# Expert loop of a hybrid decoder layer: tokens gathered for two experts at once in exact float32r parts, expert weights loaded in runs of 8 KB

## The chip, the core and the metric

The kernel runs on one core of a Trainium2 chip. The metric is the device time of one execution in microseconds (us). The core's engines are named as in the profile: PE (TensorE matmul; PEld is its weight load), DVE (VectorE), ACT (ScalarE), POOL (GpSimd) and SP (SyncE, which here only issues transfers; SPq is its queue).

## The reference, cut to what matters

512 tokens of width 1024 go through one decoder layer. The first sub-layer (dilated and stick-breaking attention) ends in x1 = x + gate1 * (...). The change bears on the second one:

```python
u = rms_norm(x1, g_norm_ffn) * (1 + scale2) + shift2           # [512, 1024]
# a group (of 4) and two of its 8 experts are picked for each token
for e in range(32):                                            # 32 experts, 1024 -> 512 -> 1024
    xc = u[tokens of e]
    y  = (silu(xc @ w_g[e]) * (xc @ w_u[e])) @ w_d[e]
    out[tokens of e] += weight * y
out = x1 + gate2 * out
```

Everything is float32. Each expert's weights are 3 * 1024 * 512 * 4 bytes = 6.29 MB, and all 32 experts are computed, each on up to CAP = 64 tokens at a time (more rounds would follow if an expert had more; with these inputs none does).

## The kernel before

There is no scheduler: each engine's program is written out by hand, and semaphores order them. The attention part runs to about 412 us. From there to 480 us the output projection (`split_product`, float32r high and low parts) makes x1 tile by tile in `xs`, and x1's transposes and the router's `logits` follow tile by tile. DVE then works through the router (a chain of small operations after `lg_ps`) and writes `RE`, the rank of each token in each expert.

The expert loop starts there. For expert e, in PE's order:

- `gate_up(e)` (L982): 8 steps of K = 128, each as two 64-column halves of the array, float32, into PSUM bank 2.
- `gather(e+1)` (L959): a one-hot matrix `hot` (tokens by 64 slots, DVE L1671) times the normalised tokens `xn`, in float32: the tokens of the next expert, by slot.
- `transpose_h(e)` (L990), which waits for DVE's `h`; then `transpose_x(e+1)` (L969), which waits for ACT's copy `xe` of the gathered tokens (L1278).
- `down(e)` (L1000): 4 steps in two halves, after DVE has copied the transposed h (L1803).

Meanwhile ACT takes `exp(-gate)` (`sig`, L1282), and DVE makes h from it in four operations (L1795, L1797, L1799, L1801), later the modulated transposed tokens `xeT` (L1773, L1783) and the weighted output `ye` (L1811), which POOL scatters to `y_rows` (L569). DVE's `one_hot(e+1)` stands right behind L1811.

SP loads the weights into three buffers. The load of expert e + 3 is issued in pieces as expert e frees its buffer (`refill`): half of gate and up after `gu_ps`, the other half after the same half of expert e + 2 has landed, down after `dn_ps`. Gate and up lie in HBM as rows of 512 floats, down as rows of 1024:

```python
src = w[0, bass.ds(e, 1), rows].rearrange("e (k p) n -> p (e k) n", p=P)     # runs of 2 KB
src = w_expert_down[0, bass.ds(e, 1)].rearrange("e (k p) n -> p (e k) n", p=P)  # runs of 4 KB
```

After the last expert SP loads `y_rows` back (in runs of 8 KB), DVE adds the two outputs of each token to x1 (L1858, L1859), and SP stores the result.

Earlier, during the projections, PE transposes the modulation rows three times (`mod_columns(r)`, L605) so that they stand as columns `cols`; the columns of rounds 1 and 2 are those of the second norm.

## Time and profile before

| | |
|---|---|
| time, median of 3 runs | 1013.75 us (1013.54 to 1014.18) |
| profiled execution: its own time, its span | 1013.75 us, 1011.9 us |
| PE busy | 924.4 us (91%) |
| DVE busy | 468.7 us (46%) |
| ACT, POOL busy | 193.4 us (19%), 125.2 us (12%) |
| moved by DMA | 271.01 MB, of which the SP queue 264.41 MB in 112116 packets |
| mean granted TensorE clock | 0.970 of full speed |

Busy time of an engine is a sum over the whole span; it does not say which wait ends last in a stage. "Idle before <-X" in a row is the time in which that engine stood still just before the instruction, and what released it. PE's rows give a matmul's start and a modelled end, so the distance between two starts is the safer reading. A float32 matmul shows as two records on PE.

### The profile page before, as it was taken

How to read it: one execution, taken by the hardware profiler on the slowest of the kernel's cores; microseconds unless marked ns; L12 is line 12 of the kernel's file. 1: busy time of each engine (PE TensorE's matmuls, PEld its weight loads, DVE VectorE, ACT ScalarE, POOL GpSimd, SP SyncE). 2: the span in 40 equal slices, each digit the busy share in tenths (PEclk: the TensorE clock that was granted, in tenths of full speed). 3: DMA queues.
4: the chain of work that ended last, by engine and by line, in shares of the span. 5: the costliest groups of instructions: out<-in, count | busy, mean ns of one | idle time of the engine just before them, and what ended most of it. 6: DMA issues, size and time to landing. Idle time of an engine off the chain costs nothing.

```text
span 1011.9 us, 11514 instructions
## 1 busy us (share of the span) xinstructions
PE 924.4 (91%) x4335; PEld 497.7 (49%) x4335; DVE 468.7 (46%) x762; ACT 193.4 (19%) x327; POOL 125.2 (12%) x159
## 2 busy tenths in 40 slices
PE   3699999988989999699899999999999999999980
PEld 2266789977776665388433333333333333333330
DVE  2432555367687666523643343343343343343334
ACT  3432333333335332202100000000000000000000
POOL 1000222004223122600000000000000000000000
PEclk9799999998999999799999999999999999999996
DMA  9886672202050204623799999999999999999976
GB/s 347 289 284 229 220 245 84 84 1 95 22 156 27 84 1 166 248 100 124 281 380 396 392 397 393 395 395 394 397 393 396 392 397 393 395 395 396 396 277 257
DMA packets 116278, 271.01 MB, mean 268 GB/s; under 512 B 8565, under 2 KB 20869, under 8 KB 112661
## 3 DMA queue, kind: packets, MB, share of 16 engines
q1 hardware_dynamic: 112116, 264.41, 70.5%
q0 software_dynamic: 2944, 5.29, 1.5%
q10 hardware_dynamic: 1184, 0.87, 0.3%
q8 instruction: 22, 0.36, 0.1%
q14 instruction: 12, 0.09, 0.0%
HBM read 263.70 MB, written 11.03 MB: 272 GB/s over the span
## 4 chain that ended last, share of the span: by engine, by line
DMA 41%; PE 41%; SPq 6%; DVE 5%; issue 4%; ACT 3%; DVEq 0%; POOLq 0%; POOL 0%; ACTq 0%
DMA arena<-in_w_expert_up 38%; PE ps L639 23%; SPq L407 4%; PE ps L982 3%; PE ps L595 2%; PE ps L791 2%; SPq L362 2%; PE ps L1000 1%; PE ps L959 1%; PE ps L816 1%; DMA arena<-in_w_ada 1%; DMA arena<-y_rows 1%; ACT xn L1173 1%; PE ps L800 1%; PE ps L745 1%
## 5 line engine op out<-in xcount | busy, mean ns | idle before, releaser
L982 PE MATMUL ps<-arena,hT 128*64 128x512 f32 x1024 | 225.7, 592 | 3.5 <-DMA arena<-in_w_expert_up 1.9
L982 PEld LDWEIGHTS ps<-arena,hT 128*64 128x64 f32 x1024 | 73.7, 137 | 149.6 <-issue 145.1
L1000 PE MATMUL ps<-arena,hT 128*64 128x512 f32 x512 | 116.9, 598 | 0.6 <-issue 0.6
L959 PE MATMUL ps<-xn,hT 128*64 128x512 f32 x512 | 115.4, 592 | 0.9 <-DVE hT L1671 0.9
L639 PE MATMUL ps<-slot_r,xs_r 128*128 128x512 f32 x320 | 106.1, 404 | 0.5 <-issue 0.5
L639 PE MATMUL ps<-xs_r,slot_r 128*128 128x512 f32 x320 | 103.7, 406 | 3.0 <-DVE hT_r L1376 2.9
L1795 DVE TENSOR_SCALAR hT<-hT 128x256 f32<-128x256 f32 x32 | 9.4, 294 | 191.4 <-ACT hT L1282 191.4
L639 PE MATMUL ps<-slot_r,hT_r 128*128 128x512 f32 x224 | 88.6, 395 | 0.0
L639 PEld LDWEIGHTS ps<-slot_r,xs_r 128*128 128x128 f32 x320 | 77.1, 261 | 10.6 <-ACT arena L1147 2.5
L1282 ACT ACTIVATE hT<-ps 128x256 f32<-128x256 f32 x32 | 12.3, 384 | 359.2 <-PE ps L982 359.2
L959 PEld LDWEIGHTS ps<-xn,hT 128*64 128x64 f32 x512 | 36.6, 137 | 73.1 <-issue 72.0
L639 PEld LDWEIGHTS ps<-xs_r,slot_r 128*128 128x128 f32 x320 | 60.1, 194 | 19.9 <-issue 5.9
L566 POOL COPY idx<-small 128x1 int32 (+1 forms) x32 | 6.5, 203 | 506.8 <-DVE hT L1811 506.8
L1000 PEld LDWEIGHTS ps<-arena,hT 128*64 128x64 f32 x512 | 34.1, 136 | 60.6 <-issue 60.6
L639 PE MATMUL ps<-hT_r,slot_r 128*128 128x512 f32 x160 | 63.7, 398 | 0.0
L530 POOL TENSOR_TENSOR slot_r<-arena,slot_r 128x2048 fp32r<-128x2048 f32 x10 | 46.8, 4682 | 92.3 <-ACT slot_r L1100 92.2
L1811 DVE SCALAR_TENSOR_TENSOR hT<-ps,wcol,modr 128x512 f32<-128x512 f32 x32 | 24.0, 751 | 72.6 <-PE ps L1000 72.6
L639 PEld LDWEIGHTS ps<-slot_r,hT_r 128*128 128x128 f32 x224 | 54.5, 243 | 4.7
L1797 DVE RECIPROCAL hT<-hT 128x256 f32<-128x256 f32 x32 | 56.1, 1753 | 1.1
L1349 DVE TENSOR_TENSOR slot_r<-arena,slot_r 128x2048 fp32r<-128x2048 f32 x14 | 32.1, 2290 | 51.9 <-ACT slot_r L1100 51.9
L1544 DVE RECIPROCAL arena<-arena 128x512 f32<-128x512 f32 x16 | 53.6, 3353 | 0.6
L1100 ACT ACTIVATE slot_r<-arena 128x2048 fp32r<-128x2048 f32 x24 | 45.5, 1904 | 6.1 <-DMA arena<-in_w_in 4.4
(261 smaller groups left out, 963.5 us busy)
## 6 DMA issues: line engine op xcount, KB each, us to landing
arena<-in_w_expert_gate SPq DMA_DIRECT2D x64, 1024.0 KB, 13.2
arena<-in_w_expert_up SPq DMA_DIRECT2D x64, 1024.0 KB, 14.6
arena<-in_w_expert_down SPq DMA_DIRECT2D x32, 2048.0 KB, 17.0
xn<-in_w_ada SPq DMA_DIRECT2D x16, 1024.0 KB, 5.0
arena<-in_w_in SPq DMA_DIRECT2D x12, 1024.0 KB, 7.8
arena<-in_w_ada SPq DMA_DIRECT2D x8, 1024.0 KB, 14.3
arena<-in_w_branch_gate SPq DMA_DIRECT2D x4, 2048.0 KB, 8.4
xs<-in_x SPq DMA_DIRECT2D x8, 512.0 KB, 8.5
```

The source lines that it names most:

```text
L362: sp.dma_start(ada_piece(k), ada_rows[:, k, 0:2048]).then_inc(ada_in[k], 16)
L407: sp.dma_start(w_gu(b)[:, g, ks], src).then_inc(gu_in[b][kh], 16)
L530: pool.tensor_tensor(w_half(w_lo(j), j, half), w_half(w_raw(j), j, half), w_half(w_hi(j), j, half).bitcast(F32), ALU.subtract).then_inc(wl ...
L639: mm = pe.matmul(out_ps, lhsT, rhs, start=(k == 0 and i == 0), stop=(k == KC - 1 and i == 2))
L959: mm = pe.matmul(ps[64 * h:64 * h + 64, 0, :], hot[:, hb, t, :], xn[:, t, h * CH:(h + 1) * CH], start=(t == 0), stop=(t == NT - 1), skip_g ...
L982: mm = pe.matmul(ps[64 * h:64 * h + 64, 2, :], xeT[:, k % 4, k // 4, :], w_gu(b)[:, :, k, 256 * h:256 * h + 256], start=(k == 0), stop=(k ...
L1000: mm = pe.matmul(ps[64 * h:64 * h + 64, 4, :], hhT[:, f % 2, 64 * (f // 2):64 * (f // 2) + 64], w_dn(b)[:, f, h * CH:(h + 1) * CH], start= ...
L1100: act.activation(w_half(w_hi(j), j, half), w_half(w_raw(j), j, half), ACT.Copy).then_inc(whi_ok, 1)
L1349: dve.tensor_tensor(w_half(w_lo(j), j, half), w_half(w_raw(j), j, half), w_half(w_hi(j), j, half).bitcast(F32), ALU.subtract).then_inc(wlo ...
L1544: dve.reciprocal(gT[:, f, :], gT[:, f, :]).then_inc(gate_ok, 1)
L1797: dve.reciprocal(tden, tden).then_inc(moe_dve, 1)
L1811: dve.scalar_tensor_tensor(out=ye[:, hb, :], in0=ps[:, 4, :], scalar=wcol[:, 0:1], in1=gate2h, op0=ALU.mult, op1=ALU.mult).then_inc(y_ok, 1)
```

## The change

What it does, by place:

- **Gather for a pair.** `one_hot` is written once for two experts (128 slots, full width of the array), in float32r. The gather runs in float32r: x1 is split exactly into a high part `xs_r` (ACT) and a low part `xn_r` (POOL, high subtracted), and each of the four token tiles is multiplied twice. A `gather(g, half)` makes 512 of the 1024 columns for both experts of a pair; one such half is done per expert, two experts ahead. `transpose_x` now stands ahead of `transpose_h`.
- **The norm's factor per slot.** x1 is no longer scaled ahead of the gather. `rstd`, also split into two parts, is gathered by four matmuls of two columns (`rstd_by_slot`, once per pair), added up by DVE (`keep_rstd`, once per pair), and applied in ACT's copy `xe`.
- **Weights in runs of 8 KB.** The 1024 input channels are dealt to partitions as (p k) where they were (k p), so that gate and up come as 8 KB runs, and down too. So x1, the router's weights and the columns `cols` take that order as well: DVE writes x1 permuted into `xn` (strided reads of PSUM and SBUF), and before the last expert's h it puts x1 = high + low back in order (`x1n`, four operations of 1024 columns).
- **Columns through HBM.** The last two `mod_columns` are gone; POOL writes the rows to HBM and reads them back as columns (`columns(r)`, ahead of its rope work of units 8 and 17).
- One buffer each for `ye`, `idx` and the one-hot where there were two; h is made in place.

```diff
-            def gather(e, hb):
-                pe.wait_ge(hot_ok, e + 1)
-                if not later(e):
-                    pe.wait_ge(xn2_ok, NT)
-                if later(e):
-                    pe.wait_ge(xe_ok, e)
+            def rstd_by_slot(q):
+                pe.wait_ge(hot_ok, q + 1)
+                if later(q):
+                    pe.wait_ge(sr_ok, q)
+                else:
+                    pe.wait_ge(lo1_ok, NT + 1)
                 for t in range(NT):
-                    for h in range(2):
-                        mm = pe.matmul(ps[64 * h:64 * h + 64, 0, :], hot[:, hb, t, :],
-                                       xn[:, t, h * CH:(h + 1) * CH], start=(t == 0), stop=(t == NT - 1),
-                                       skip_group_check=True)
+                    mm = pe.matmul(ps[:, 3, 256:258], hot_r[:, t, :], rstd_r[:, t, :], start=(t == 0),
+                                   stop=(t == NT - 1), skip_group_check=True)
+                mm.then_inc(sr_ps, 1)
+            def gather(g, half):
...
+                for t in range(NT):
+                    for part in (xs_r, xn_r):
+                        mm = pe.matmul(ps[:, 6 * half, :], hot_r[:, t, :], part[:, t, half * CH:(half + 1) * CH],
+                                       start=(t == 0 and part is xs_r), stop=(t == NT - 1 and part is xn_r))
                 mm.then_inc(gx_ps, 1)
...
-            def expert(e, b, hb, loads, more=True):
-                gate_up(e, b, loads)
+            def expert(e, b, loads, xb, j, pair, more=True):
+                gate_up(e, b, loads, xb, j)
                 if not later(e):
                     slot_tables(0)
                 if more:
-                    gather(e + 1, 1 - hb)
+                    if j == 0:
+                        rstd_by_slot(pair + 1)
+                    gather(e + 2, j)
+                    transpose_x(e + 2)
                 else:
                     keep_clock(3)
                 transpose_h(e)
-                if more:
-                    transpose_x(e + 1)
                 down(e, b, loads)
...
+            for t in range(NT):
+                pool.wait_ge(hi1_ok, t + 1)
+                pool.wait_ge(x1t_ps, t + 1)
+                pool.tensor_tensor(xn_r[:, t, :], xn[:, t, :], xs_r[:, t, :].bitcast(F32), ALU.subtract
+                                   ).then_inc(lo1_ok, 1)
...
-                    src = w[0, bass.ds(e, 1), rows].rearrange("e (k p) n -> p (e k) n", p=P)
-                    sp.dma_start(w_gu(b)[:, g, ks], src).then_inc(gu_in[b][kh], 16)
+                    src = w[0, bass.ds(e, 1)].rearrange("e (p k) n -> p (e k n)", k=KC)[:, run]
+                    sp.dma_start(w_gu(b)[:, g, ks].rearrange("p k n -> p (k n)"), src).then_inc(gu_in[b][kh], 16)
...
-                src = w_expert_down[0, bass.ds(e, 1)].rearrange("e (k p) n -> p (e k) n", p=P)
-                sp.dma_start(w_dn(b), src).then_inc(dn_in[b], 16)
+                src = w_expert_down[0, bass.ds(e, 1)].rearrange("e (h p k) n -> p (e h) (k n)", h=2, k=2)
+                sp.dma_start(w_dn(b).rearrange("p (h k) n -> p h (k n)", h=2), src).then_inc(dn_in[b], 16)
```

On PE, one expert of the loop before (arena holds the weights, hT the small tiles):

```order
L982 MATMUL ps<-arena,hT 64x512 x16
L959 MATMUL ps<-xn,hT 64x512 x8
L990 MATMUL ps<-ident,hT 128x128 x2
L969 MATMUL ps<-ident,hT 128x128 x4
L1000 MATMUL ps<-arena,hT 64x512 x8
```

and the first expert of a pair in the changed kernel, whose lines are its own (L987 is `rstd_by_slot`, L1000 the gather, L1009 `transpose_x`, L1031 `transpose_h`, L1041 `down`):

```order
L1023 MATMUL ps<-arena,hT 64x512 x16
L987 MATMUL ps<-rstd_r,hT_r 128x2 x4
L1000 MATMUL ps<-xs_r,hT_r 128x512
L1000 MATMUL ps<-xn_r,hT_r 128x512
...
L1009 MATMUL ps<-ident,hT 128x128 x4
L1031 MATMUL ps<-ident,hT 128x128 x2
L1041 MATMUL ps<-arena,hT 64x512 x8
```

The gather is eight full-width matmuls behind the four small ones, and the two transposes have changed places; the second expert of a pair is the same without L987.

On DVE, the start of the loop before. L1671 is `one_hot(1)`, L1753 to L1757 the first of eight slot tables, L1760 and L1761 their result, L1792 to L1801 expert 0's h:

```order
L1783 TENSOR_TENSOR hT<-hT,cols 128x512
L1671 TENSOR_TENSOR hT<-crep,small 128x256
L1753 TENSOR_SCALAR small<-crep,trig 128x128
...
L1761 TENSOR_SCALAR small<-ps,crep 128x32
L1792 COPY wcol<-small 128x1
L1795 TENSOR_SCALAR hT<-hT 128x256
L1797 RECIPROCAL hT<-hT 128x256
```

and the same place in the changed kernel (L1726 is `one_hot` of the second pair, L1734 `keep_rstd`):

```order
L1823 TENSOR_SCALAR small<-ps,crep 128x32
L1726 TENSOR_TENSOR hT_r<-crep,small 128x512
L1848 COPY wcol<-small 128x1
L1734 TENSOR_REDUCE slot_rstd<-ps 128x1
L1853 TENSOR_SCALAR hT<-hT 128x256
L1855 RECIPROCAL hT<-hT 128x256
```

The one-hot has moved from ahead of the slot tables to behind them, and `keep_rstd` stands between `wcol` and the first operation of h; in the loop it stands there for the first expert of each pair.

## Rows read from the trace of the kernel before

**Rows 1.** The page, the chain that ended last by line.
```profile
DMA arena<-in_w_expert_up 38%; PE ps L639 23%; SPq L407 4%; PE ps L982 3%; PE ps L595 2%; PE ps L791 2%; SPq L362 2%; PE ps L1000 1%; PE ps L959 1%; PE ps L816 1%; DMA arena<-in_w_ada 1%; DMA arena<-y_rows 1%; ACT xn L1173 1%; PE ps L800 1%
```

**Rows 2.** Stretches: length, busy of PE, PEld, DVE, ACT, POOL, then clock, DMA share, GB/s.
```profile
552.00:960.00 408.00, 400.10 (x1872) 136.86 (x1870) 157.31 (x269) 26.12 (x53) 31.97 (x54) 1.00 1.04 395
998.00:1002.00 4.00, 0.00 (x0) 0.00 (x0) 3.93 (x4) 0.00 (x0) 0.00 (x0) 0.50 1.01 426
```

**Rows 3.** Timeline of PE alone, gate_up of experts 0, 1, 30 and 31: start, us.
```profile
496.10 7.09 PE L982 MATMUL ps<-arena,hT 128*64 128x512 f32 x32 [1.67 <-DVE hT L1783]
513.47 7.04 PE L982 MATMUL ps<-arena,hT 128*64 128x512 f32 x32
...
955.37 3.60 PE L982 MATMUL ps<-arena,hT 128*64 128x512 f32 x16
...
976.30 3.65 PE L982 MATMUL ps<-arena,hT 128*64 128x512 f32 x16 [1.02 <-DMA arena<-in_w_expert_up]
```

**Rows 4.** Timeline of all engines, one expert of the loop.
```profile
559.18 7.04 PE L982 MATMUL ps<-arena,hT 128*64 128x512 f32 x32
...
566.05 3.60 PE L959 MATMUL ps<-xn,hT 128*64 128x512 f32 x16
...
566.26 0.38 ACT L1282 ACTIVATE hT<-ps 128x256 f32<-128x256 f32 x1 [11.21 <-PE ps L982]
...
566.68 0.30 DVE L1795 TENSOR_SCALAR hT<-hT 128x256 f32<-128x256 f32 x1 [6.13 <-ACT hT L1282]
...
569.25 0.42 DVE L1801 TENSOR_TENSOR hT<-hT,ps 128x256 f32<-128x256 f32 x1
...
569.73 0.44 PE L990 MATMUL ps<-ident,hT 128*128 128x128 f32 x2
...
570.93 3.65 PE L1000 MATMUL ps<-arena,hT 128*64 128x512 f32 x16
```

**Rows 5.** Timeline of the last expert, behind its gate_up.
```profile
983.47 0.44 PE L990 MATMUL ps<-ident,hT 128*128 128x128 f32 x2 [0.73 <-DVE hT L1801]
...
984.47 3.65 PE L1000 MATMUL ps<-arena,hT 128*64 128x512 f32 x16 [0.56 <-issue]
```

**Rows 6.** The chain that ended last, in order of time: the output projection's matmuls.
```profile
430.42 24.71 PE ps L639 x108
```

**Rows 7.** Timeline of the output projection's stage: small matmuls with full weight loads.
```profile
466.77 1.87 PE L898 MATMUL ps<-wr,arena 128*128 128x36 f32 x16
```

**Rows 8.** Timeline during the projections: PE's second transpose of modulation rows.
```profile
160.23 0.60 PE L605 MATMUL ps<-ident,modr 128*128 128x128 f32 x4
```

**Rows 9.** Timelines from the last tile of x1 to the first gathers.
```profile
476.59 1.06 ACT L1260 ACTIVATE xn<-xs 128x1024 f32<-128x1024 f32 x1 [3.59 <-DVE xs L1655]
...
478.79 0.20 ACT L1083 ACTIVATE st<-st 128x4 f32<-128x4 f32 x1
...
480.85 0.31 DVE L1695 TENSOR_TENSOR small<-small,crep 128x144 f32<-128x144 f32 x1
...
488.94 0.42 DVE L1671 TENSOR_TENSOR hT<-crep,small 128x256 f32<-128x256 f32 x1
...
489.42 1.08 PE L959 MATMUL ps<-xn,hT 128*64 128x512 f32 x4 [0.94 <-DVE hT L1671]
...
505.05 1.51 PE L959 MATMUL ps<-xn,hT 128*64 128x512 f32 x6
```

**Rows 10.** Timeline of units 16 and 17 of the projections, POOL beside DVE.
```profile
163.28 0.17 DVE L1321 SCALAR_TENSOR_TENSOR st<-st 128x8 f32<-128x8 f32 x1
163.30 0.48 POOL L513 TENSOR_TENSOR xn<-xn,trig 128x128 f32<-128x128 f32 x1
...
163.49 0.32 DVE L1322 SCALAR_TENSOR_TENSOR st<-st 128x8 f32<-128x8 f32 x1
```

**Rows 11.** Groups by line: busy us, mean ns of one, idle before.
```profile
L530 POOL TENSOR_TENSOR slot_r<-arena,slot_r 128x2048 fp32r<-128x2048 f32 x10 | 46.8, 4682 | 92.3 <-ACT slot_r L1100 92.2
L1858 DVE TENSOR_TENSOR xs<-xs,arena 128x1024 f32<-128x1024 f32 x4 | 4.9, 1225 | 10.0 <-DMA arena<-y_rows 10.0
```

More of the change, by code:

```diff
@@ L224, in hybrid_layer @@
                                     for i in range(3))
-        idx = [sb(f"idx{b}", [P, 1], I32) for b in range(2)]
+        idx = sb("idx", [P, 1], I32)
+        rstd_r = sb("rstd_r", [P, NT, 2], F32R)
+        slot_rstd = sb("slot_rstd", [P, 1])
+        x1n = arena[:, EXP_W:EXP_W + NT * D].rearrange("p (t n) -> p t n", t=NT)
         wcol = sb("wcol", [P, 1])
@@ L569, in store @@
                 pool.indirect_dma_start(
-                    out=y_rows, out_offset=bass.IndirectOffsetOnAxis(ap=idx[b][:, 0:1], axis=0),
-                    in_=ye[:, b, :], in_offset=None, bounds_check=last_row, oob_is_err=False,
-                ).then_inc(y_out[b], 16)
-            for b in range(2):
-                store(b, b, b, 0)
-            with pool.Fori(1, NE // 2) as i:
-                for b in range(2):
-                    store(i * 2 + b, b, i * 2 + b, i)
+                    out=y_rows, out_offset=bass.IndirectOffsetOnAxis(ap=idx[:, 0:1], axis=0),
+                    in_=ye, in_offset=None, bounds_check=last_row, oob_is_err=False,
+                ).then_inc(y_out, 16)
+            store(0, 0)
+            with pool.Fori(1, NE) as e:
+                store(e, e)
             def pool_round(rnd):
@@ L1014, in expert @@
                 transpose_h(e)
-                if more:
-                    transpose_x(e + 1)
                 down(e, b, loads)
-            gather(0, 0)
-            transpose_x(0)
-            expert(0, buffer_of(0), 0, 1)
-            with pe.Fori(0, (NE - 2) // (2 * NBUF)) as i:
-                for j in range(1, 2 * NBUF + 1):
-                    expert(i * (2 * NBUF) + j, buffer_of(j), j % 2, i * 2 + (j // NBUF + 1))
-            expert(NE - 1, buffer_of(NE - 1), 1, (NE - 1) // NBUF + 1, more=False)
+            rstd_by_slot(0)
+            for g in range(2):
+                gather(g, g)
+                transpose_x(g)
+            for e in range(6):
+                expert(e, buffer_of(e), e // NBUF + 1, e // 2 % 2, e % 2, e // 2)
+            with pe.Fori(0, 2) as i:
+                for n in range(12):
+                    e = 6 + n
+                    expert(i * 12 + e, buffer_of(e), i * 4 + (e // NBUF + 1), e // 2 % 2, e % 2, i * 6 + e // 2)
+            for e in (NE - 2, NE - 1):
+                expert(e, buffer_of(e), e // NBUF + 1, e // 2 % 2, e % 2, e // 2, more=False)
             def pe_round(rnd):
                 slot_tables(rnd * (2 * NT))
-                with pe.Fori(0, NE) as e:
-                    k = rnd * NE + e
-                    gather(k, 0)
-                    transpose_x(k)
-                    gate_up(k, 0, rnd * NE + (e - (NE - 12)))
-                    transpose_h(k)
-                    down(k, 0, rnd * NE + (e - (NE - 12)))
+                with pe.Fori(0, NE // 2) as i:
+                    rstd_by_slot(rnd * (NE // 2) + i)
+                    for j in range(2):
+                        g = rnd * NE + i * 2 + j
+                        gather(g, j)
+                        transpose_x(g)
+                    for j in range(2):
+                        k, loads = rnd * NE + i * 2 + j, rnd * NE + i * 2 + (j - (NE - 12))
+                        gate_up(k, 0, loads, 0, j)
+                        transpose_h(k)
+                        down(k, 0, loads)
             more_rounds(pe, pe_round)
@@ L1842, in dve_round @@
                 assert at[0] == ROUND_STEPS
-                with dve.Fori(0, NE) as e:
+                with dve.Fori(0, NE // 2) as i:
                     dve.wait_ge(tables_ok, rnd + 1)
-                    k = rnd * NE + e
-                    one_hot(e, 0, k)
-                    xm, b2 = store_xT(k)
-                    store_xT2(k, xm, b2, k * NSTEP + 1)
-                    expert(k, 0, rnd * NE + (e - NE // 2), more=False, col=e)
+                    q = rnd * (NE // 2) + i
+                    one_hot(i, q)
+                    keep_rstd(q)
+                    for j in range(2):
+                        store_xT(q * 2 + j, j, 0)
+                    for j in range(2):
+                        expert(q * 2 + j, j, q, 0, more=False, col=i * 2 + j)
             ROUND_STEPS = 3 + 4 * NT
```

327 lines of the change are left out of this document (180 added, 147 removed).

## Prediction

> **What bounds the kernel now.** I read the page first: its chain gives 38% of the span to the loads of the expert weights [rows 1], and the stretches by engine show the transfer engines full through the expert loop, share 1.04 at 395 GB/s, with PE busy for 400 of 408 us at full clock [rows 2]. Both could be the limit, so the question goes to PE's own timeline. gate_up of expert 1 starts at 513.47 and that of expert 30 at 955.37 [rows 3]: 441.90 / 29 = 15.24 us per expert. The transfers need more than that: 6.29 MB of weights and 0.13 MB of stored outputs (1024 token-expert pairs of 4 KB, over 32 experts) at 395 GB/s are 16.26 us. So the loads are slower than PE from the start, and yet PE does not wait for them, because it begins with three experts loaded and that lead of loads is eaten at about 1 us per expert. It runs out only at the end: without a stall the second half of expert 31's gate_up would stand at 955.37 + 15.24 + 3.43 = 974.04 (3.43 is half of 566.05 - 559.18 = 6.87, the length of a gate_up), and it stands at 976.30 [rows 3, 4]. All that the loads cost PE is 2.26 us. The page's chain names them because it is followed back from the last wait.
>
> What makes the 15.24 us is a loop through three engines [rows 4]. Count from the end of gate_up, 566.05. ACT starts on the gate at +0.21, DVE's h is ready at 569.67 (+3.62), PE transposes it at +3.68, then transposes x and starts `down` at +4.88; the next gate_up follows 3.49 us later (559.18 + 15.24 - 570.93) and takes 6.87 us. The gather (8 matmuls, 16 records, 3.4 us) fits almost exactly under the 3.6 us that PE would wait for h anyway. A faster gather is therefore worth nothing by itself.
>
> **The change, part by part.**
>
> The 8 KB runs. Packets of 8 KB are seen in the load of `y_rows`: 426 GB/s [rows 2]. At that rate an expert's 6.42 MB take 15.08 us for 16.26. The stream then no longer falls behind PE, and what it gives back is the last stalls, -2.26 us. It needs little for that: after the first refill there are 28.67 loads to the one that is waited for last; they will start about 1.4 us later than now (below) and should end 1.6 us earlier, which is 0.105 us each, and 398 GB/s gives it. Upper end of the cost: nothing regained.
> The Trainium skill ("Perfetto Trace Analysis", DMA Optimizations) says that going from 2 KB pieces to 4 or 8 KB can improve throughput dramatically when a kernel is DMA-bound. If the loop were bound so, 29 x 1.18 = 34 us would be gained; that is a rival below. By that rule the trace agrees on the rate, not on what is bound.
>
> The loop, second expert of a pair. The gather is 8 float32r matmuls; the output projection's run at 24.71 / 108 = 0.229 us [rows 6], so 1.83 us for 3.43. Its results are out about 0.17 later, and ACT's copy and PE's `transpose_x` fit between the gather's modelled end and `down` now, 570.93 - 569.65 = 1.28 [rows 4]: done by about +3.3, before h at +3.62. What was between h and `down` was 4.88 - 3.68 = 1.20 us with `transpose_x` in it; in the last expert, without it, it is 984.47 - 983.47 = 1.00 [rows 5]. New period 15.24 - 0.20 = 15.04 us, the upper end being no gain, 15.24.
>
> The loop, first expert of a pair. DVE now stands at `keep_rstd` ahead of h's first operation, and that waits for the four small matmuls, which PE issues behind gate_up. Small matmuls with full weight loads go at 1.87 / 16 = 0.117 us each [rows 7]: 0.47 us, about 0.15 until DVE sees them, the reduction 0.17 (as the short L1321 [rows 10]), and about 0.1 to the next start: +0.89, where h's first operation now starts at +0.63 [rows 4]. I take 0.27 us; bounds 0 (if it hides) and 0.6 (weight loads at twice the price). Period 15.31. Mean of both 15.175, over the 30 periods from expert 1 to 31: -1.95 us (bounds -6 and +6). Queued behind the wait are h and so everything on PE.
>
> From x1 to expert 1. (a) ACT makes the last high part after its seed, 478.99 + 1.06 = 480.05 [rows 9]. POOL then subtracts 1024 columns: 4.68 / 2 = 2.34 us [rows 11], until 482.4. At 480.85 DVE reaches L1695, the first router operation with two SBUF inputs. DVE operations of that kind stand still while POOL works on SBUF: L1322 took 0.32 us for the 0.17 of its like, and ended 0.03 us after POOL's L513, 163.81 against 163.78 [rows 10]. So the router chain is 1.45 us later (0 if POOL comes late enough to find DVE first, 1.9 at most).
> The Trainium skill ("SBUF — State Buffer", SBUF: two separate sides) states this as a rule: GpSimd and a DVE operation with two SBUF inputs share a port pair, and whoever starts first holds it for a whole instruction. By that rule the delay is the rest of POOL's instruction, as the row shows; without it this term would be 0.
> (b) The one-hot doubles to 512 columns. From 0.42 us for 256 [rows 9] and 1.225 for 1024 [rows 11] follow 0.69 for 512: +0.27 on the path. (c) Ahead of the first gate_up stand now 0.47 of small matmuls, two gathers of 1.83, two ACT copies and two `transpose_x`, in series on PE: 7.15 us against 496.10 - 489.42 = 6.68, +0.47. (d) The second pair's one-hot stands behind the slot tables. Before, PE went from the tables' matmuls straight to the gather at 505.05 [rows 9]. Now DVE's two operations on the tables' results (an estimate of 0.5 us), then the one-hot (0.69), then the small matmuls come first, and h of expert 0 waits behind `keep_rstd`: worked through, gate_up of expert 1 stands 25.75 us after the first gather instead of 513.47 - 489.42 = 24.05, so (c) and (d) are +1.7 together. (e) x1's last add reads PSUM and SBUF with a stride: 0.1, bounds 0 and 0.7 (twice its time).
>
> Before that. The two `mod_columns` on PE go, four transposes each, 0.60 us less what overlaps [rows 8]: -0.9 us for both. POOL's two detours through HBM are covered by its pauses (it is busy for 12% of the span); if the second did not fit ahead of unit 17's rope work, this gain is lost.
>
> The end. The four `x1n` operations stand between expert 30's output and expert 31's h. They have the length of a gate_up: DVE is free at about +1.0, they take 4 x 1.26 [rows 11] and end at +6.1, h starts at +7.5. With strided reads at 1.6 times the price they would end 1.4 us late. I take 0.25.
> The Trainium skill ("SBUF — State Buffer", Door 1) says that each access that crosses to a new 16-byte line pays a penalty; no run here shows it, and by it these terms would be at their upper ends.
>
> **Sum**, against the profiled execution's own time of 1013.75 us, which is also the median: -0.9 + 0.1 + 1.45 + 0.27 + 1.7 - 1.95 - 2.26 + 0.25 = -1.34, which gives 1012.4 us.
>
> **Rivals.**
> 1. The sum as worked, 1010 to 1014. Chance 0.40; around two thirds of it within 0.2% (2 us), which is about what a measurement of this kernel can tell from no change.
> 2. The small matmuls and `keep_rstd` hide under the drain of gate_up, and POOL blocks DVE for less: period 15.04, another -4, 1008.4. For it: 0.26 us is small against ACT's own start. Chance 0.24, faster.
> 3. The other side: `keep_rstd` costs the first expert of each pair more. Place: DVE behind `wcol`; price: 15 pairs times what h starts later; from 0.36 us per pair on (instead of 0.27) it takes back the whole gain, from 0.50 on the kernel is slower by over 0.2%, and at 0.9 it ends at 1021.9. For it: nothing in the trace has a matmul of two columns, and the wait crosses from PE to DVE and back with no slack. Chance 0.19, slower.
> 4. The 8 KB runs do not raise the rate of a mixed stream: the loads start 1.4 us later (-0.9 + 0.1 + 1.45 + 0.27 + 0.47) and the last one is waited for 1.4 us later than now: 1013.75 + 1.4 + 0.25 = 1015.4. Against it the 426 GB/s. Chance 0.08.
> 5. The loop is stream-bound after all: 980. Against it the even 15.24 us. Chance 0.03.
> 6. Something else, PE's clock above all (granted in full through the loop [rows 2]; PE's pauses grow with the shorter gather, by about 1.4 us per expert). Chance 0.06, mostly slower.
>
> **How the numbers follow.** Likeliest is the first, so 1012.4. The range must reach into the second and the third: 1007 to 1018. Faster by over 0.2%: 0.10 + 0.24 + 0.03 + 0.03 = 0.40; slower: 0.03 + 0.16 + 0.02 + 0.03 = 0.24; the same: 0.36.
>
> **What the profile after would show.** gate_up starts alternate 15.3 and 15.0 us apart, no wait of gate_up for a load, transfers at 415 to 426 GB/s or with gaps between them; the router's L1695 stretched by about 1.4 us beside POOL; expert 1's gate_up near 516. Wrong it would be if the two distances are both near 15.0 (rival 2), if one is above 15.6 (rival 3), or if gate_up still waits for loads at the end (rival 4).

## The result, and the profile after

The changed kernel takes 1020.94 us in the median of 4 runs (1020.31 to 1021.79), the kernel before 1013.64: ratio 1.0065, with a 95% interval from 1.0046 to 1.0083. Measured once more beside the experiments, the ratio was 1.0050 (1.0037 to 1.0063). So the change makes the kernel slower by 0.5 to 0.65%, 5 to 7 us (the two pairs of medians are 7.3 and 5.2 us apart), where I forecast 1012.4 and a range of 1007 to 1018. The execution profiled below took 1020.31 us, its span is 1018.5 (before 1013.75 and 1011.9).

The loop first. The stretches of the kernel after (length, busy of PE, PEld, DVE, ACT, POOL, clock, DMA share, GB/s) answer to [rows 2]:

```profile
504.00:508.00 4.00, 2.70 (x11) 2.31 (x11) 2.39 (x7) 0.00 (x0) 0.00 (x0) 0.68 0.95 324
508.00:512.00 4.00, 3.22 (x10) 2.18 (x9) 1.77 (x3) 0.69 (x1) 0.00 (x0) 0.50 1.02 430
512.00:516.00 4.00, 3.39 (x12) 1.30 (x12) 1.71 (x3) 0.00 (x0) 0.00 (x0) 0.54 0.70 295
...
552.00:960.00 408.00, 369.62 (x1713) 170.79 (x1711) 155.50 (x268) 28.93 (x54) 34.04 (x52) 1.00 1.00 416
```

The transfers rose from 395 to 416 GB/s, as forecast, and PE lost 30 us of busy time in the loop. But the timeline of PE, where every gate_up starts, answers to [rows 3] like this:

```profile
495.42 7.09 PE L1023 MATMUL ps<-arena,hT 128*64 128x512 f32 x32
...
517.92 7.05 PE L1023 MATMUL ps<-arena,hT 128*64 128x512 f32 x32
533.00 7.07 PE L1023 MATMUL ps<-arena,hT 128*64 128x512 f32 x32
548.39 7.06 PE L1023 MATMUL ps<-arena,hT 128*64 128x512 f32 x32
```

The distances are 15.08 and 15.39, and so on alternately; expert 31 starts at 974.85, so the mean over 30 periods is 456.93 / 30 = 15.23 us. Before it was 15.24. And expert 1 starts 22.50 us behind expert 0, where it was 17.37 and I expected 18.6. In those 22.50 us stand the three stretches above with a mean granted clock of 0.68, 0.50 and 0.54: from about 505.4 to 515.7 it was at the lower level, 1.2 GHz.

The end of the kernel after, in the timeline of all engines:

```profile
974.85 7.07 PE L1023 MATMUL ps<-arena,hT 128*64 128x512 f32 x32
...
975.76 9.74 DVE L1886 TENSOR_TENSOR arena<-xs_r,xn_r 128x1024 f32<-128x1024 f32 x4
976.01 2.28 POOL L599 COPY idx<-small 128x1 int32 x1 [13.16 <-DVE hT L1868]
...
981.95 0.39 ACT L1337 ACTIVATE hT<-ps 128x256 f32<-128x256 f32 x1 [14.71 <-PE ps L1023]
...
985.61 0.28 DVE L1853 TENSOR_SCALAR hT<-hT 128x256 f32<-128x256 f32 x1
...
988.64 0.50 PE L1031 MATMUL ps<-ident,hT 128*128 128x128 f32 x2 [3.95 <-DVE hT L1859]
...
989.71 5.35 PE L1041 MATMUL ps<-arena,hT 128*64 128x512 f32 x16 [0.56 <-issue]
...
995.10 0.75 DVE L1868 SCALAR_TENSOR_TENSOR hT<-ps,wcol,modr 128x512 f32<-128x512 f32 x1 [5.49 <-PE ps L1041]
```

Read it from DVE's side. The four `x1n` operations take 9.74 us, 2.43 each. ACT has the gate ready at 982.34, and DVE comes to it only at 985.61. PE has then waited 3.95 us, and its `down` takes 5.35 us instead of 3.65. The stretches there show the granted clock: up through the wait, and down in part of what follows.

```profile
984.00:988.00 4.00, 0.69 (x2) 0.00 (x0) 3.90 (x5) 0.00 (x0) 0.00 (x0) 1.00 0.00 0
988.00:992.00 4.00, 2.79 (x10) 1.24 (x12) 0.98 (x3) 0.00 (x0) 0.00 (x0) 0.76 0.02 4
992.00:996.00 4.00, 3.06 (x12) 0.85 (x8) 0.75 (x1) 0.00 (x0) 0.00 (x0) 0.81 0.00 0
```

The last output stands at 995.10, 6.9 us later than before.

Set side by side, from the two profiled executions: up to DVE's variance operation (the first behind the last tile of x1) the changed kernel is 1.78 us ahead; from there to the first gather's matmuls it loses 0.57; to gate_up 0 another 0.53; to gate_up 1 5.13; to the last output 2.49; and it regains 0.34 behind that. The sum is 6.60, the difference of the spans.

### The profile page after: what moved, and what is told of

Read it like the earlier page. It is cut to its first block, busy times and chain, and to the rows that moved or that the text cites. A ratio compares the mean times of both kernels' runs of the same rounds, so it can differ in the third digit from the quotient of the medians.

```text
span 1018.5 us, 11036 instructions
## 1 busy us (share of the span) xinstructions
PE 894.8 (88%) x4141; PEld 539.7 (53%) x4141; DVE 481.3 (47%) x765; ACT 195.8 (19%) x328; POOL 144.0 (14%) x168
## 4 chain that ended last, share of the span: by engine, by line
PE 76%; DVE 7%; issue 6%; ACT 5%; DMA 4%; SPq 2%; ACTq 0%; POOLq 0%; DVEq 0%; POOL 0%
PE ps L668 22%; PE ps L1023 21%; PE ps L1041 12%; PE ps L1000 6%; ACT hT L1333 2%; PE ps L1009 2%; PE ps L626 2%; PE ps L819 2%; SPq L377 2%; PE ps L844 1%; DMA arena<-in_w_ada 1%; DMA xn<-in_w_ada 1%; PE ps L1031 1%; DMA arena<-y_rows 1%; ACT xn L1223 1%
## 5 line engine op out<-in xcount | busy, mean ns | idle before, releaser
L1023 PEld LDWEIGHTS ps<-arena,hT 128*64 128x64 f32 x1024 | 87.5, 137 | 131.8 <-issue 131.8
L1041 PE MATMUL ps<-arena,hT 128*64 128x512 f32 x512 | 119.8, 609 | 18.1 <-issue 17.5
L1041 PEld LDWEIGHTS ps<-arena,hT 128*64 128x64 f32 x512 | 41.1, 139 | 74.9 <-issue 74.9
L599 POOL COPY idx<-small 128x1 int32 (+1 forms) x32 | 11.9, 373 | 447.5 <-DVE hT L1868 447.5
L1000 PE MATMUL ps<-xs_r,hT_r 128*128 128x512 f32 x128 | 54.3, 425 | 0.0
L1000 PE MATMUL ps<-xn_r,hT_r 128*128 128x512 f32 x128 | 51.3, 401 | 0.0
```

What stands on the lines that cost most here:

```text
L1000: mm = pe.matmul(ps[:, 6 * half, :], hot_r[:, t, :], part[:, t, half * CH:(half + 1) * CH], start=(t == 0 and part is xs_r), stop=(t == NT ...
L1023: mm = pe.matmul(ps[64 * h:64 * h + 64, 2, :], xeT[:, xb, k, CAP * j:CAP * (j + 1)], w_gu(b)[:, :, k, 256 * h:256 * h + 256], start=(k == ...
L1041: mm = pe.matmul(ps[64 * h:64 * h + 64, 4, :], hhT[:, f % 2, 64 * (f // 2):64 * (f // 2) + 64], w_dn(b)[:, f, h * CH:(h + 1) * CH], start= ...
```

## The experiments

Executions of one kernel differ by more here than the lists of times before suggested: 66 executions of the kernel before beside these experiments lie between 1011.3 and 1021.0 us. So beside each ratio stand distances within the profile, most of which repeat to a few hundredths of a us where the clock is the same. This table is read from the profiles' timelines: from DVE's variance operation to the first gather's matmuls (A), from there to gate_up 0 (B), from gate_up 0 to gate_up 1 (C), from gate_up 31's start to the last output (D), and the length of the last `down` (E), all in us.

| kernel | A | B | C | D | E |
|---|---|---|---|---|---|
| before | 11.06 | 6.68 | 17.37 | (stall) | 3.65 |
| before, 8 KB runs | 11.07 | 6.68 | 17.37 | 15.24 | 3.65 |
| after | 11.63 | 7.21 | 22.50 | 20.25 | 5.35 |
| after, again | 11.61 | 8.80 | 21.07 | 20.23 | 5.35 |
| x1n two and two | 11.62 | 8.49 | 18.64 | 15.32 | 3.65 |
| x1n, output strided | 11.62 | 8.79 | 21.06 | 17.02 | 3.65 |
| last low part on ACT | 11.33 | 9.96 | 21.05 | 20.37 | 5.35 |
| keep_rstd on ACT | 11.62 | 8.50 | 18.62 | 20.60 | 5.51 |
| and transpose_h first | 11.62 | 8.46 | 17.91 | 20.94 | 5.81 |
| fillers behind the tables | 11.61 | 8.70 | 19.71 | 21.44 | 6.34 |
| early one-hot | 11.62 | 8.80 | 17.33 | 20.65 | 5.56 |
| four mended | 11.62 | 8.57 | 17.31 | 15.32 | 3.65 |
| five mended | 11.62 | 8.65 | 17.30 | 15.32 | 3.65 |
| four mended, 2 KB runs | 11.63 | 8.47 | 17.31 | (stall) | 3.65 |

### 1. x1n behind two experts instead of one

```diff
-                if e == NE - 2:
-                    for t in range(NT):
+                if e in (NE - 3, NE - 2):
+                    for t in range(2 * (e - NE + 3), 2 * (e - NE + 3) + 2):
```

> Edit: of the four x1n operations, two stand behind expert 29's output and two behind expert 30's, instead of all four behind expert 30's. Theory A (the strided operation costs 2.43 us and not the 1.26 that I took, 9.74 us for four; that makes h of the last expert 3.2 us late, and the last down another 1.7 us long because PE then has waited 3.95 us and its clock falls): two operations are 4.9 us and end before the next gate_up does, so the last h starts 0.7 us behind its gate_up again, the last down takes 3.65 us, and the kernel is 4.9 us faster than the changed one: 1020.9 - 4.9 = 1016.0. Rival B (what is late at the end is the store of expert 30, whose index copy and indirect transfer took 2.28 and 2.52 us beside DVE, and the single ye buffer): two operations behind each of two experts hold POOL up twice, the end moves by less than 1 us: 1020 to 1021.5. Rival C (the low clock in the last down comes from the last expert's own gap and not from the longer wait): 1020.9 - 3.2 = 1017.7, the last down still over 5 us.

Measured: 1014.96 us, ratio 1.0007 (0.9988 to 1.0026), so 4.4 to 5.9 us less than the changed kernel's two measurements. The timeline of its last expert:

```profile
974.18 4.88 DVE L1886 TENSOR_TENSOR arena<-xs_r,xn_r 128x1024 f32<-128x1024 f32 x2
...
980.79 0.29 DVE L1853 TENSOR_SCALAR hT<-hT 128x256 f32<-128x256 f32 x1 [1.54 <-ACT hT L1337]
...
984.90 3.65 PE L1041 MATMUL ps<-arena,hT 128*64 128x512 f32 x16 [0.56 <-issue]
```

DVE now waits 1.54 us for the gate instead of the gate for DVE, D falls by 4.93 us, and `down` is 3.65. POOL's index copy is still long (2.23 us) and nothing comes of it. Theory A holds to 0.1 us; rivals B and C fall. In the table E is over 5.3 in all seven profiles in which PE waits 3.93 to 4.08 us there, and 3.65 in the others, one of them with a wait of 2.42 us. E also varies among the seven, from 5.35 to 6.34, for nearly the same wait: in those with more than 5.35 the clock fell while PE was still waiting.

### 2. x1n with the stride on the output

```diff
-  x1n[:, t, :].rearrange("p (c k) -> p c k", k=KC),
-  xs_r[:, t, :].bitcast(F32).rearrange("p (k c) -> p c k", k=KC),
-  xn_r[:, t, :].bitcast(F32).rearrange("p (k c) -> p c k", k=KC),
+  x1n[:, t, :].rearrange("p (c k) -> p k c", k=KC),
+  xs_r[:, t, :].bitcast(F32).rearrange("p (k c) -> p k c", k=KC),
+  xn_r[:, t, :].bitcast(F32).rearrange("p (k c) -> p k c", k=KC),
```

> Edit: the four x1n operations read both inputs in their own order and write the output with a stride of 8 elements, instead of reading with a stride of 128 and writing in order; same place, same result. Theory A (each input that is read with a stride costs its own access per element, so an operation with two of them takes 2.43 us and one whose inputs are in order 1.23): about 1.3 us each, 5.2 us for four, done before the next gate_up is; 4.9 us less than the changed kernel. Rival B (any stride, of the output too, halves the rate): 2.4 us each, and nothing gained. Rival C (the output alone with a stride is worse than the two inputs, since a write of 4 bytes to a line is dearer): over 2.5 us each, and slower.

Measured: ratio 1.0031 (1.0016 to 1.0045). The group of the operation (min, median, max in ns):

```profile
L1886 DVE TENSOR_TENSOR arena<-xs_r,xn_r x4: 2019/2028/2033, 975.2 to 981.4; 128x1024 f32<-128x1024 f32 x4
```

2.03 us each, between the 1.3 of theory A and the 2.4 of rival B, so neither holds as it stands, and rival C falls: one stride on the output costs 0.80 us over the 1.23 of an operation in order [rows 11], two strides on the inputs cost 1.20. It still brings D down by 3.2 us, because PE's wait is 2.42 us instead of 3.95 and the clock stays up. The Trainium skill ("SBUF — State Buffer", Door 1) says that each access that crosses to a new 16-byte line pays a penalty. I had taken only a small part of that penalty into my value; the three rows now agree with the page in direction, and it has no price for it.

### 3. The second pair's one-hot ahead of the slot tables

```diff
+            one_hot(1, 1)
             slot_tables(0, link)
...
-                if more and j == 0:
+                if more and j == 0 and later(e):
                     one_hot(pair + 1, pair + 1)
```

> Edit: the one-hot of the second pair is made ahead of the slot tables instead of behind them. Theory A (PE waited 1.3 us for that one-hot behind the tables' matmuls, its clock fell to the lower level and the gather, the transposes and most of the first down ran at half rate): the small matmuls and the gather follow the tables' matmuls without a pause, the granted clock stays at 1.00 from 504 to 516, and expert 1's gate_up starts at about 515.0 instead of 517.92 (0.69 us later tables, then 3.6 us saved): the kernel is 3 us faster than the changed one, 1017.9. Rival B (the clock falls because of what PE does in the tables' stage, small matmuls with pauses between them, whatever follows): the clock still falls, and only the wait of 1.3 us less 0.7 is saved: 1020.3.

Measured: ratio 1.0047 (1.0025 to 1.0069), which by itself tells nothing, as its interval holds both readings. C tells: 17.33, against 18.64 where the clock happens to stay up without the edit and 21.05 to 22.50 where it falls. The stretches of this kernel:

```profile
504.00:508.00 4.00, 3.39 (x22) 2.70 (x21) 2.90 (x8) 0.58 (x1) 0.00 (x0) 1.00 0.82 266
508.00:512.00 4.00, 3.23 (x16) 1.65 (x18) 2.42 (x5) 0.11 (x1) 0.00 (x0) 1.00 1.02 430
```

So the wait costs 1.3 us, and the clock, where it falls, 2.4 to 3.9 more. In all four kernels with this edit C is 17.30 to 17.33; in the six others that have DVE's and PE's order of the changed kernel there (in one of them keep_rstd is ACT's) it is 18.62 and 18.64 in two and 21.05 or more in four. A seventh with the wait, but with another order of PE behind it (experiment 6), has 17.91 and kept its clock. So the clock fell in four of seven with the wait and in none of four without it, which points to the wait but is few profiles.

### 4. Fillers behind the tables

```diff
                     slot_tables(0)
+                    keep_clock(3)
```

> Edit: three matmuls on the unit matrix (the same as those that the kernel has ahead of the router's rank) are put on PE behind the slot tables' matmuls, where PE waits for the one-hot; they add work and no result. Their like takes 2.84 us for three at full clock, so they end at about 507.2, 1.5 us after PE could have started on the small matmuls. Theory A (the low clock of 504 to 516 comes from PE's 1.3 us without work, and costs about 3 us): the clock stays at 1.00, the gather takes 1.8 us and the down 3.65, and expert 1's gate_up starts at about 516.5, 1.4 us earlier in spite of the added work: 1019.5. Rival B (the clock is not what makes expert 1 late): the added work only delays, 1.5 us later, 1022.4. If the clock falls all the same, the pause of the tables' stage before it is what counts.

Measured: 1021.55 us, ratio 1.0059 (1.0039 to 1.0079), C 19.71 and the clock 1.00 from 508 to 516. The fillers cost 1.07 us against 18.64 and save 1.3 to 2.8 against 21.05 to 22.50; in the time nothing of either is seen. The profile agrees with A. The time does not decide: its median is nearer to rival B's 1022.4 than to A's 1019.5, and PE's last `down` was the longest of all here (E 6.34).

### 5. keep_rstd on ACT

```diff
+            def keep_rstd(q):
+                act.wait_ge(sr_ps, q + 1)
+                act.wait_ge(xe_ok, q * 2)
+                act.activation(rstd_two[:], ps[:, 3, 256:258], ACT.Copy, accum_out=slot_rstd[:, 0:1]).then_inc(sr_ok, 1)
...
-                if more and j == 0:
-                    keep_rstd(pair + 1)
```

> Edit: in the expert loop keep_rstd (the sum of the two columns into the slots' norm factor) is made by ACT behind its gate operation, with its accumulator, instead of by DVE ahead of h. Theory A (the first expert of a pair is 0.30 us longer than the second, 15.39 for 15.09, because DVE waits for the small matmuls ahead of h): both periods become 15.09, 15 pairs give 15 x 0.30 = 4.5 us: 1016.4. Rival B (the 0.30 us is PE's, whose small matmuls stand ahead of the gather, so that the gather, ACT's copy and the transposes of x end later than h): the first period falls by less than 0.1 us, 1020.0 or more; ACT's copy then may even start later, 1021.5.

Measured: ratio 1.0066 (1.0043 to 1.0090), nothing gained, as B said. Why, is read from the first expert of a pair. The kernel after, where PE's gate_up ends at 570.36 (it starts at 563.49 and is 6.87 long):

```profile
570.48 0.60 PE L987 MATMUL ps<-rstd_r,hT_r 128*128 128x2 f32 x4
570.59 0.38 ACT L1337 ACTIVATE hT<-ps 128x256 f32<-128x256 f32 x1 [12.34 <-PE ps L1023]
...
571.13 0.16 DVE L1734 TENSOR_REDUCE slot_rstd<-ps 128x1 f32<-128x2 f32 x1 [5.99 <-PE ps L987]
571.23 0.29 DVE L1853 TENSOR_SCALAR hT<-hT 128x256 f32<-128x256 f32 x1
...
573.80 0.42 DVE L1859 TENSOR_TENSOR hT<-hT,ps 128x256 f32<-128x256 f32 x1
573.97 0.66 PE L1009 MATMUL ps<-ident,hT 128*128 128x128 f32 x4 [0.93 <-ACT hT L1333]
574.47 0.40 PE L1031 MATMUL ps<-ident,hT 128*128 128x128 f32 x2
```

and the same place with keep_rstd on ACT (gate_up ends 2.07 us later by the profile's clock):

```profile
573.08 0.29 DVE L1860 TENSOR_SCALAR hT<-hT 128x256 f32<-128x256 f32 x1 [5.84 <-ACT hT L1343]
...
576.02 0.65 PE L1010 MATMUL ps<-ident,hT 128*128 128x128 f32 x4 [0.91 <-ACT hT L1334]
576.52 0.40 PE L1032 MATMUL ps<-ident,hT 128*128 128x128 f32 x2
```

h starts 0.2 us sooner, and PE does not care: it transposes x first, and x is late by itself, since the small matmuls stand ahead of the gather. The transposes of h begin where those of x end, at 576.52 as at 574.47.

### 6. And transpose_h first

```diff
+                if more and j == 0:
+                    pe.wait_ge(sr_ok, pair + 2)
                 transpose_h(e)
+                if more and j == 0:
+                    transpose_x(e + 2)
```

> Edit: keep_rstd on ACT as in the experiment before, and in the first expert of each pair transpose_h stands ahead of transpose_x on PE. Theory A (keep_rstd on ACT alone moved the first period only from 15.39 to 15.37, because two things are late there by the same 0.3 us: h behind keep_rstd, and transpose_x behind the small matmuls, ahead of transpose_h; with both gone h is transposed as soon as it is there): first period 15.1, second 15.09, 15 pairs give 4.2 us: the changed kernel less 4.2, 1016.7. Rival B (down then waits for transpose_x instead, since it stands behind it): period 15.3 or more, within 1 us of the changed kernel.

Measured: 1015.84 us, ratio 1.0014 (0.9996 to 1.0032), 3.7 to 5.2 us less than the changed kernel, and periods of 15.15 and 15.09. The first period fell by 0.24 us, as theory A said; that is 3.6 us in 15 pairs, and C is 0.7 us shorter too. Not shown is that both edits were needed. `transpose_h` first with keep_rstd left on DVE was not run, and in the rows of the kernel after above h is ready at 574.22 (573.80 + 0.42), 0.25 us before PE comes to it at 574.47. From these two rows I estimate that the order alone would have given up to 0.2 us of the 0.24; what is shown is that keep_rstd on ACT alone gives next to nothing, 15.38 for 15.39.

### 7. The last low part off POOL

```diff
-            for t in range(NT):
+            for t in range(NT - 1):
                 pool.wait_ge(hi1_ok, t + 1)
...
+            act.activation(xn_r[:, NT - 1, :], xn[:, NT - 1, :], ACT.Copy).then_inc(lo1_ok, 1)
```

> Edit: the low part of the last tile of x1 isn't subtracted by POOL; ACT writes a rounded copy of x1 in its place (the gathered tokens of that tile then are not exact: each is x1 taken twice). Theory A (POOL's 2.34 us on SBUF hold up DVE's first router operation with two SBUF inputs, 1.32 us instead of 0.31): that operation takes 0.31 us beside the ACT copy, and the distance from DVE's variance operation (the first behind the last tile of x1) to the first small matmuls falls from 11.62 to 10.6 us: 1.0 us less than the changed kernel. Rival B (it is the operation's own data or ACT that slows it): still 1.3 us and 11.6.

Measured: 1023.01 us, ratio 1.0068 (1.0041 to 1.0094). In the kernel after, DVE's operation lasts until POOL's ends (the first line is DVE's variance operation, from which distance A counts):

```profile
476.58 0.16 DVE L1717 TENSOR_SCALAR st<-st 128x4 f32<-128x4 f32 x1
...
478.30 2.34 POOL L587 TENSOR_TENSOR xn_r<-xn,xs_r 128x1024 fp32r<-128x1024 f32 x1 [4.08 <-ACT xs_r L1317]
...
479.49 1.32 DVE L1756 TENSOR_TENSOR small<-small,crep 128x144 f32<-128x144 f32 x1
```

and without POOL it takes 0.31:

```profile
477.37 0.16 DVE L1721 TENSOR_SCALAR st<-st 128x4 f32<-128x4 f32 x1
...
479.86 0.31 DVE L1760 TENSOR_TENSOR small<-small,crep 128x144 f32<-128x144 f32 x1
```

Counted from the variance operation it ends at 4.23 us in the one and at 2.80 in the other, so POOL makes DVE's chain 1.43 us later. (The operation itself is only 1.01 us longer in this profile because it also starts 0.42 later; in the ten others with POOL's subtraction it takes 1.40 to 1.74 us and ends at 4.22 to 4.24 as well.) Theory A is right on the cause and wrong on the price: the distance A fell by 0.29 us, not by 1.0. PE's own timeline of that kernel shows what took over:

```profile
479.31 7.09 PE L967 MATMUL ps<-modr,ident 128*128 128x512 f32 x12
486.24 0.43 PE L973 MATMUL ps<-small,strict 128*128 128x160 f32 x2
```

L967 is `keep_clock(6)`, the fillers that are there to keep the clock. They run in part at the lower level and end at 486.2, and the rank's matmuls behind them start at that moment, 1.3 us after DVE's operation ahead of them ended (484.96). The kernel before has the same picture, with 485.95 and 487.23:

```profile
480.30 7.09 PE L937 MATMUL ps<-xs,ident 128*128 128x512 f32 x12
487.23 0.43 PE L943 MATMUL ps<-small,strict 128*128 128x160 f32 x2
```

### 8. The 8 KB runs alone, in the kernel before

Its two load functions are those of the changed kernel, nothing else differs (the diff is that of the change).

> The kernel before with one part of the change alone: the expert weights are loaded in the runs of the changed kernel, 8 KB instead of 2 KB for gate and up and 8 instead of 4 KB for down. The rows then belong to other columns of x than the kernel multiplies them with, so what the experts compute is not the reference's; every instruction and every byte loaded is the same. Theory A (the runs are worth the last stalls and no more): the waits of gate_up for loads at the end are gone, the periods stay 15.24, 2.3 us less than before: 1011.4. Rival B (the stream limits the loop in some hidden way): more than 5 us less. Rival C (the rate of a mixed stream is not raised): the stalls stay, 1013.7.

Measured: 1011.10 us, ratio 0.9963 (0.9949 to 0.9978), 2.2 to 5.2 us less; the profile says more exactly what of it is the runs'. Its PE goes through the last experts without a wait,

```profile
955.40 7.04 PE L982 MATMUL ps<-arena,hT 128*64 128x512 f32 x32
...
970.64 7.04 PE L982 MATMUL ps<-arena,hT 128*64 128x512 f32 x32
```

15.24 apart as before, and its last output is at 985.88 instead of 988.16: 2.28 us. Theory A; rival C falls, and so does rival B, as every period is 15.23 or 15.24.

### 9. Four mended places, and the same with the old runs

Edits 1, 3, 5 and 6 together.

> Edits: the two behind and two behind of x1n, the early one-hot, keep_rstd on ACT, and transpose_h first in the first expert of each pair. Theory A (they are separate terms: 5.9 us as measured for x1n, 1.3 us for the one-hot as the distance between the first two gate_ups shows at full clock, 18.64 against 17.33, and 4.2 us in the loop): 1020.9 - 5.9 - 1.3 - 4.2 = 1009.5, that is 0.4% faster than the kernel before. Rival B (with PE 0.15 us per expert faster the stream of loads becomes the limit, at 416 GB/s 6.42 MB take 15.43 us, more than the 15.09 of PE): gate_up waits for loads in the last experts, 1011 to 1013.

Measured: 1009.60 us, ratio 0.9959 (0.9944 to 0.9974), where 1009.5 was expected. No gate_up waits for a load. The distances say the same term by term: C 17.31, D 15.32, periods of 15.15 and 15.09, each as in the experiment that had that edit. So the terms are separate, and the change mended so is faster than the kernel before.

> The kernel with four mended places (1009.6 us, 0.41% faster than before), its expert weights loaded in the runs of before again (2 KB for gate and up, 4 KB for down); the rows then belong to other columns than the kernel multiplies them with, so the experts' results are not the reference's, while instructions and bytes are the same. Theory A (with PE at 15.12 us per expert, a stream of 395 GB/s and 16.26 us per expert eats the lead of loads sooner and makes the loop wait): before's stall was 2.3 us with a period of 15.24; 29 periods of 0.12 us less and a start that is 1.5 us later add 29 x 0.12 - 1.5 = 2 us of waiting: +4.3 us, 1013.9. Rival B (the runs are worth the old stalls only): +2.3, 1011.9. Rival C (nothing, since the rate of the loads doesn't depend on the runs once the loop is faster): 1009.6.

Measured: 1016.43 us, ratio 1.0016 (0.9996 to 1.0036), 5.8 us slower than with 8 KB. In its profile from gate_up 1 to the last output 477.07 us pass, against 468.78. From expert 27 on gate_up waits in each (PE's timeline):

```profile
913.89 3.65 PE L1024 MATMUL ps<-arena,hT 128*64 128x512 f32 x16 [0.85 <-DMA arena<-in_w_expert_up]
...
930.42 3.65 PE L1024 MATMUL ps<-arena,hT 128*64 128x512 f32 x16 [1.20 <-DMA arena<-in_w_expert_up]
...
981.38 3.65 PE L1024 MATMUL ps<-arena,hT 128*64 128x512 f32 x16 [2.57 <-DMA arena<-in_w_expert_up]
```

930.42 - 913.89 = 16.53 us is the period there, the stream's and no longer PE's. Theory A, and more of it than I had worked out: the lead is gone five experts from the end, and each then costs over 1 us. The 8 KB runs are worth 2.3 us to the slower loop and 6 to 8 to the faster one (5.8 by the ratios, 8.3 by the two profiles).

### 10. A fifth edit: both first gathers ahead of both transposes

```diff
             for g in range(2):
                 gather(g, g)
+            for g in range(2):
                 transpose_x(g)
```

> A fifth edit on the kernel with four mended places: both gathers of the first pair are issued ahead of the two transpose_x, so that PE multiplies while ACT makes its first copy, instead of waiting 0.78 us for it with its clock at the lower level. The clock fell during these first gathers in seven of eight profiles of kernels with the changed front, and gate_up 0 then came 8.5 to 8.8 us behind the first small matmuls, against 7.21 in the one where it did not. Theory A (the second gather fills the wait): the distance becomes 7.2 to 7.6 with the clock low and 6.4 at full clock: 1.1 us less than with four, 1008.5. Rival B (the clock stays low for longer now, since PE works on at half rate and then waits for two copies in series): 8.4 and no gain.

Measured: 1007.84 us, ratio 0.9921 (0.9898 to 0.9943). But B is 8.65, against 8.57 with four: at its own place the edit gave nothing, since PE then waits 1.67 us ahead of the second `transpose_x`, for the second copy and DVE. The clock fell here all the same, although PE multiplied on through the first copy; rival B has it right. What is lower in this profile lies ahead of the edit, where the code is the same: DVE's variance operation stands at 475.25 instead of 477.54. Over the twelve profiles with the changed front this point lies between 475.25 and 481.26. I do not claim the fifth edit as a gain; whether the two kernels differ stays open.

### 11. The changed kernel once more

> The changed kernel once more, with nothing edited, beside the others. In its first profile the clock fell to the lower level from about 504 to 516, and expert 1's gate_up came 22.50 us after expert 0's; in the profiles of two experiments whose code is the same there, one edited at the end and one on ACT, it stayed at 1.00, and the distance was 18.64 us in the former. Theory A (where the clock falls is chance from one execution to the next, for the same instructions): the distance is 18.6 or 22.5, the time between 1015 and 1022 with a median near 1020. Rival B (it falls there whenever nothing later or earlier is edited): 22.5 again, and the median 1020.9 within 1 us.

Measured: 1019.31 us (1018.55 to 1021.19), ratio 1.0050 (1.0037 to 1.0063). Its stretches:

```profile
490.00:494.00 4.00, 3.22 (x9) 2.20 (x9) 2.43 (x13) 0.69 (x1) 0.00 (x0) 0.67 1.01 426
504.00:508.00 4.00, 2.75 (x20) 1.86 (x16) 2.25 (x9) 0.38 (x1) 0.00 (x0) 1.00 0.41 100
508.00:512.00 4.00, 3.23 (x12) 2.15 (x12) 3.01 (x6) 0.68 (x1) 0.00 (x0) 0.71 0.98 414
512.00:516.00 4.00, 3.33 (x12) 1.79 (x14) 1.71 (x3) 0.01 (x1) 0.00 (x0) 0.50 1.01 426
```

The same instructions, and the clock falls in the first gathers, where it had stayed up in the first profile, and later in C. C is 21.07, neither of the two values that I named. That where it falls is chance (theory A) holds; that it falls somewhere in B or C, as it did in all twelve profiles with the changed front, does not look like chance.

## Why the prediction was wrong, by its steps

**Before x1.** I took -0.9 for the two `mod_columns` and +0.1 for the strided add. The add took 1.12 us for 0.69, +0.44. The median of the variance operation's start over the twelve profiles is 477.45, against 478.36: -0.9. That agrees with my -0.8, but the start varies by 6 us from profile to profile, so it is no test of it.

**(a) POOL blocks DVE, +1.45, and (b), +0.27.** Measured together 0.56. The block is real, and it makes DVE's chain 1.43 us later, the price that I gave (by my own rows it would have been 1.26: 482.4 + 0.03 against 480.85 + 0.31). But I costed it on DVE's chain alone. PE has its fillers there, which end 1.3 us after DVE's input in the kernel before and in that of experiment 7; in the changed kernel the two end together, at 485.6. All but 0.29 us of the block went into a slack of DVE's. I had not asked what PE does while the router runs. Wrong, by 1.2 us in the pessimistic direction.

**(c) and (d), +1.7.** Right at full clock, with the two distances taken from different profiles: 7.21 - 6.68 and 18.64 - 17.37 are +0.53 and +1.27, 1.8 together. What I had not in the sum is the clock. B is 8.5 to 8.8 in ten and 9.96 in one of twelve profiles, so 1.25 us or more above 7.21, and C is 2.4 to 3.9 above 18.64 in four of six. Both places have in common that PE has shorter work than before with waits between (1.21 us for the one-hot, 0.78 for each ACT copy), and in neither did the clock fall in the two profiles with the old gathers, where B is 6.68 and C 17.37 both times. I had this as "something else, PE's clock above all", with a chance of 0.06, and looked for it in the loop, where it never fell, instead of at the start, where PE waits. For C experiment 3 points to the wait for the one-hot: with it the clock fell in four of seven profiles, without it in none of four, nor in the one with fillers in its place. For B the cause stays open: it fell in eleven of twelve, also where experiment 10 had filled the first wait. The Trainium skill ("TensorE: Matmul & The Clock Gate", Part 1) says that how many matmuls of one kernel run at the low level varies from run to run; the table agrees.

**The loop, -1.95.** Measured 456.93 us for the 30 periods, against 457.2: -0.3. The rival of `keep_rstd` was the wrong one too: its wait is worth nothing as long as transpose_x comes first. The step that failed is "done by about +3.3, before h at +3.62", which I had worked out for the second expert of a pair and used for the first without the 0.47 us of the small matmuls; with them it gives +3.75, behind h: `transpose_x` ends at about +4.1 in the first expert of a pair (574.47 for a gate_up that ended at 570.36), because the small matmuls move the gather by 0.47 us, ACT's copy starts 0.2 us after the gather's records end and PE waits 0.93 for it. In the second expert it ends at +3.7, level with h, and 15.09 is 0.05 over my 15.04.

**The last stalls, -2.26.** Right: 2.28 with the runs alone, and no wait of gate_up for a load in the changed kernel.

**x1n, +0.25.** This term was the furthest off in the first profile, 4.93 for 0.25. I priced four operations by a DVE row whose three operands are in order, 1.26 us, and wrote down what 1.6 times that would do, 1.4 us. Measured 2.43 us, 1.9 times the 1.26; h of the last expert 3.25 us late, and on top of it PE's wait of 3.95 us brought its clock down for the last `down`, 1.7 us. D is 20.25 and with the operations split 15.32: 4.93 us, 3.2 for h and 1.7 for the clock. Even the upper end of my range for this term left the second part out.

Together: the place that I had priced at 1.45 (a) cost little, two that I had right at full clock (c, d) cost 1.3 to 5.2 us more through the clock, depending on the execution, the loop gave 1.7 us less and x1n took 4.7 more. Two steps put the time outside my range, x1n's price and the clock left out of (c) and (d): without either one alone, 1020.9 less 4.7 or less 4.0, it would have been inside. By the first profile: -1.34 - 1.0 (before x1) - 1.15 (a, b) + 3.96 (c, d and the clock) + 1.77 (loop and stalls) + 4.68 (x1n) - 0.34 (behind it) = 6.6.

## What to carry to other kernels

Price an operation on strided fp32 operands at twice its like in order until a row says otherwise, and put it where the engine waits anyway: here splitting four such operations over two experts gave back 4.4 to 5.9 of the 5 to 7 us lost. When a faster piece replaces a slower one on TensorE, look for the waits that are now uncovered at the start and the end of a loop: here the clock fell there, and where it fell behind the slot tables it cost more (2.4 to 3.9 us) than the wait did (1.3). And before costing a delay on one engine, see what its consumer is doing until then, and what else is late by nearly as much: taking keep_rstd off DVE showed nothing as long as PE had the transposes of x ahead of those of h.

## What the runs showed of the hardware that I had not expected

- DVE, 1024 fp32 columns, two inputs in SBUF: 1.23 us in order [rows 11], 2.03 with a stride of 8 elements on the output, 2.43 with a stride of 128 on both inputs. With one input in PSUM and one in SBUF, both with a stride of 8, and an output in runs of 64, 512 columns took 1.12 us instead of 0.69.
- POOL beside such an operation: its index copy took 2.28 us instead of 0.18 and ended at 978.29, 0.1 behind the first of DVE's operations, and the issue of the indirect store 2.52 instead of 0.98.
- PE's clock was at the lower level in at least part of the last `down` in seven of seven profiles with a wait of 3.93 to 4.08 us ahead of it, in none of the rest, one of which had 2.42. At the start of the loop it fell for the same instructions in some executions and not in others.
- Four float32r matmuls of two columns with full weight loads take 0.47 us on PE and hold the gather behind them for as long.
